# Order of the first transfers, of the memory's low rows, of the last head's split and of the passage from the up to the down projection

## The edit

Five parts of the kernel change. (1) SyncE issues the load of slabs 4 and 5 before the loads of the index weights and of the constants; the store of the transposed rows is issued two tiles later, and the distance product, its evacuation and the waits for the constants move from tile 3 to tile 6. (2) At the memory stage VectorE splits the memory's first low rows before slab 32's low part, not after it. (3) In the last head GpSimd copies three of the four quarters of the output projection's high rows (two before), ScalarE one (two before); the low quarter 0 is made before the gate's sum, the waits are by quarter, and the output projection's first two tiles end one after the other instead of interleaved. (4) ScalarE makes the high parts of two weight slabs before it waits for the stores of the last head's state, not one. (5) The last four tiles of the up projection (and of the query projection) are unrolled; the last tile of the up projection takes the low rows last and signals when the high rows are read; the high rows of the down projection's second part lie where only these were, and the wait for the last gated tile before the down projection goes away on TensorE.

```diff
--- before
+++ after
@@ -373,7 +373,7 @@
         top[0] = BASE + FT * T
         conv_new = take(FT, 18)
         part = DOWN_K * T
-        y_hi = [alias("y_high0", arena_at + 4 * X_AT, DOWN_K, T)] + [alias(f"y_high{j}", arena_at + 4 * (top[0] + (j - 1) * part), DOWN_K, T) for j in range(1, R)]
+        y_hi = [alias("y_high0", arena_at + 4 * X_AT, DOWN_K, T)] + [alias(f"y_high{j}", arena_at + 4 * (top[0] + i * part), DOWN_K, T) for j, i in ((1, 1), (2, 0), (3, 2))]
         y_lo = [alias(f"y_low{j}", arena_at + 4 * (BASE + j * part), DOWN_K, T) for j in range(R)]
         assert top[0] + (R - 1) * part <= ARENA
         a_ext = take(2, SEQ + 2 + DB * (DT + 2))
@@ -494,10 +494,12 @@
 
             for j in range(R):
                 sp.dma_start(ring[:, j], w_in[:, :, O_IQ + j * P:O_IQ + (j + 1) * P]).then_inc(slab_ready[j], 16)
-            sp.dma_start(w_ik[:, :, 0:64], w_in[:, :, O_IK:O_IK + 64]).then_inc(N.extra_loaded, 16)
-            sp.dma_start(w_ik[:, :, 64:80], w_in[:, :, O_IW:O_IW + 16]).then_inc(N.extra_loaded, 16)
-            sp.dma_start(consts[:, 2 * P:NCONST], const_dram[:, 2 * P:NCONST]).then_inc(N.const_loaded, 16)
-            stretch(B_IQ + R, 4, w_in, O_IQ + R * P)
+            for n in range(R, 2 * R):
+                slab(B_IQ + n, n % R, w_in[:, :, O_IQ + n * P:O_IQ + (n + 1) * P])
+                if n == R + 1:
+                    sp.dma_start(w_ik[:, :, 0:64], w_in[:, :, O_IK:O_IK + 64]).then_inc(N.extra_loaded, 16)
+                    sp.dma_start(w_ik[:, :, 64:80], w_in[:, :, O_IW:O_IW + 16]).then_inc(N.extra_loaded, 16)
+                    sp.dma_start(consts[:, 2 * P:NCONST], const_dram[:, 2 * P:NCONST]).then_inc(N.const_loaded, 16)
             stretch(B_K, 8, w_in, O_K)
             stretch(B_QQ, 16, w_in, O_Q)
             for w, s0 in ((A["w_xk"], B_MEM), (A["w_xv"], B_MEM + 16)):
@@ -644,7 +646,6 @@
                             low_part(j, q)
                     for j in range(2):
                         high_part(j, 3)
-                    for j in range(2):
                         for q in range(2, 4):
                             low_part(j, q)
 
@@ -658,7 +659,7 @@
 
             def project_split(s0, tiles, lo, split, count):
                 if s0 == B_OUT:
-                    hi_ready = lambda q: pe.wait_ge(N.in_hi, IN_OUT + max(q + 1, 3))
+                    hi_ready = chunk_waits(N.in_hi, IN_OUT)
                 else:
                     hi_ready = chunk_waits(N.in_hi, IN_XO)
                 by_chunks(s0, 2, lo, hi_ready, chunk_waits(split, count - 4))
@@ -804,7 +805,7 @@
 
             for n in range(2, B_K):
                 tile(n)
-                if n == 3:
+                if n == 6:
                     pe.wait_ge(N.rel_loaded, 16)
                     pe.wait_ge(N.const_loaded, 16)
                     mm(bank(7)[0:H, 0:NDIST], rel_sb[0:NB, :], const("dist", NB), start=True, stop=True)\
@@ -1134,10 +1135,16 @@
                 for j in range(R):
                     pe.wait_ge(N.bank_free, s0 + FREE + (j + 1 if j < 2 else R + j - 1))
                     three_products(j, R + n0 + j + 1, h_lo, N.h_low, KD * (i + 1)).then_inc(N.slab_used, 1)
-                with pe.Fori(2, tiles // R) as it:
+                last_pass = tiles // R - 1
+                with pe.Fori(2, last_pass) as it:
                     for j in range(R):
                         pe.wait_ge(N.bank_free, it * R + s0 + j + FREE - 1)
                         three_products(j, it * R + n0 + j + 1, h_lo, N.h_low, KD * (i + 1)).then_inc(N.slab_used, 1)
+                for j in range(R):
+                    closes = i == 1 and j == R - 1
+                    pe.wait_ge(N.bank_free, last_pass * R + s0 + j + FREE - 1)
+                    three_products(j, last_pass * R + n0 + j + 1, h_lo, N.h_low, KD * (i + 1), chunks=closes,
+                                   read=N.x_read if closes else None).then_inc(N.slab_used, 1)
 
             project_split(B_OUT, 16, zq_lo, N.in_lo, 8)
             norm_sums(0)
@@ -1263,7 +1270,6 @@
                           ident[0:16, 0:16])
             last.then_inc(N.conv_T, 1)
             first_tiles(B_UP, 1, IN_UP, 2 * FT)
-            pe.wait_ge(N.y_done, FT)
             with pe.Fori(0, KD // 2) as it:
                 for e in range(2):
                     pe.wait_ge(N.bank_free, it * 2 + B_DOWN + e + FREE - 1)
@@ -1383,8 +1389,6 @@
             st.then(V.tensor_tensor(t0_, l0, l1, ALU.max))
             st.then(V.tensor_tensor(t1_, l0, t0_, ALU.subtract))
             V.tensor_tensor(t2_, l1, t0_, ALU.subtract).then_inc(N.small_in, 1)
-            dve.wait_ge(N.setup_mm, 3)
-            V.tensor_copy(dist_sb[0:H, :], bank(7)[0:H, 0:NDIST]).then_inc(N.setup_evac, 1)
             low(5)
             dve.wait_ge(N.small_out, 2)
             st.then(V.tensor_tensor(t0_, t1_, t2_, ALU.add))
@@ -1404,6 +1408,8 @@
             dve.wait_ge(N.side_high, 1)
             V.tensor_tensor(w_ik_lo, w_ik, w_ik_hi.bitcast(FP32), ALU.subtract).then_inc(N.side_low, 1)
             low(7)
+            dve.wait_ge(N.setup_mm, 3)
+            V.tensor_copy(dist_sb[0:H, :], bank(7)[0:H, 0:NDIST]).then_inc(N.setup_evac, 1)
             dve.wait_ge(N.small_out, 3)
             dve.wait_ge(N.small_in, 5)
             refine(small[:, 27:29], small[:, 11:13], small[:, 35:37]).then_inc(N.small_in, 1)
@@ -1513,13 +1519,12 @@
             for n in range(29, B_MEM):
                 low(n)
 
-            low(B_MEM)
             for q in range(4):
                 c = slice(4 * q, 4 * q + 4)
                 dve.wait_ge(N.side_high, q + 2)
                 V.tensor_tensor(m_lo[:, c], mT[:, c], m_hi[:, c].bitcast(FP32), ALU.subtract).then_inc(N.side_low, 1)
-                if q == 0:
-                    low(B_MEM + 1)
+                if q < 2:
+                    low(B_MEM + q)
 
             def memory_out(n):
 
@@ -1597,7 +1602,7 @@
             def out_low(q):
 
                 c = slice(4 * q, 4 * q + 4)
-                dve.wait_ge(N.in_hi, IN_OUT + max(q + 1, 3))
+                dve.wait_ge(N.in_hi, IN_OUT + q + 1)
                 V.tensor_tensor(zq_lo[:, c], zq[:, c], x_hi[:, c].bitcast(FP32), ALU.subtract).then_inc(N.in_lo, 1)
 
             slab_low(B_HG + 1, 1)
@@ -1681,6 +1686,8 @@
                     .then_inc(N.aT_ready, 1)
                 low(4)
 
+                if last_head:
+                    out_low(0)
                 dve.wait_ge(N.gate_log, k1)
                 V.tensor_tensor(gate[:, 1], gate[:, 1], gate[:, 2], ALU.add).then_inc(N.gate_sum, 1)
 
@@ -1701,8 +1708,7 @@
                     V.tensor_scalar(osq, bank(7)[:, 0:T], -0.5 / P, -0.5 * EPS, ALU.mult, ALU.add).then_inc(N.v_ready, 1)
 
                 if last_head:
-                    for q in range(2):
-                        out_low(q)
+                    out_low(1)
                     variance()
                     dve.wait_ge(N.gate_ready, k1)
                     st.did(V.tensor_tensor(gate[:, 0], gate[:, 0], zq[:, NHG - 1], ALU.mult))
@@ -1941,10 +1947,10 @@
             conv_gate(FT // 2 - 1, 0, True)
             down_low(0, 0, 0)
             down_low(0, 0, 1)
+            st.then(V.memset(sqacc, 0.0))
             conv_gate(FT // 2 - 1, 1, False)
             y_low(1, slice(0, Y_CUT))
             y_low(1, slice(Y_CUT, DOWN_K))
-            st.then(V.memset(sqacc, 0.0))
             y_low(2, slice(0, DOWN_K))
             down_low(0, 0, 2)
             y_low(3, slice(0, DOWN_K))
@@ -2004,8 +2010,9 @@
             st.then(F(small[:, 16:19], small[:, 8:11], ACT.Ln))
             F(small[:, 24:27], small[:, 16:19], ACT.Exp, scale=-0.5).then_inc(N.small_out, 1)
             act.wait_ge(N.setup_evac, 1)
-            act.wait_ge(N.x_evac, 12)
             for f in range(KD):
+                if f % 4 == 0:
+                    act.wait_ge(N.x_evac, 9 + f // 4)
                 F(x_raw[:, f], xT[:, f], ACT.Copy, scale=G_PRE_MIX[:, f:f + 1]).then_inc(N.rows_act, 1)
 
             def slab_high(j, ready):
@@ -2042,12 +2049,12 @@
 
             act.wait_ge(N.slab_used, 2)
             act.dma_start(m_rows, mem_rows_of).then_inc(rows_loaded[3], 16)
-            act.dma_start(xt_dram, xT).then_inc(N.xT_saved, 16)
             tile(2, iqT[:, 2])
             act.wait_ge(N.small_in, 4)
             F(sqbuf[:, 0, 16:48], sqbuf[:, 0, 16:48], ACT.Exp).then_inc(N.small_out, 1)
             tile(3, iqT[:, 3])
             tile(4, iqT[:, 4])
+            act.dma_start(xt_dram, xT).then_inc(N.xT_saved, 16)
             act.wait_ge(rows_loaded[3], 16)
             for m in range(2):
                 F(junk_m, m_rows[:, m], ACT.Square, accum_out=small[:, 3 + m:4 + m]).then_inc(N.sumsq_done, 1)
@@ -2246,9 +2253,10 @@
                     n = s0 + f + 2
                     b = f % 2 if f not in (2, 3) else 4 + f
                     act.wait_ge(N.slab_used, s0 + f + 1)
-                    if f < 2:
+                    if f == 0:
                         slab_high(n % R, 16 * (n // R + 1))
```

(23 more changed lines are left out.)

## The program it belongs to

```python
def trunk_layer(x, p, lb, dsa_fn, hgrn_fn, mem_k, mem_v, conv_buf):
    h = rms_norm(x, p['g_pre_mix'])
    z = jnp.einsum('btd,de->bte', h, p['w_in'])
    ...
    o_a = dsa_fn(q, k, v, iq, iw, ik)            # sparse attention with an indexer
    ...
    o_b = rms_norm(o_b, ...) * jax.nn.silu(hg)   # 16 heads of a gated linear recurrence
    u = jax.nn.sigmoid(ga) * o_a + jax.nn.sigmoid(gb) * o_b
    x = x + rms_norm(jnp.einsum('bte,ed->btd', u, p['w_out']), p['g_post_mix'])
    h = rms_norm(x, p['g_pre_x'])
    x = x + rms_norm(cross_attend(h, p['w_xq'], mem_k, mem_v, p['w_xo']), p['g_post_x'])
    h = rms_norm(x, p['g_pre_ffn'])
    y, new_buf = conv_ffn(h, conv_buf, p['w_up'], p['conv_w'], p['conv_b'], p['w_down'])
    return x + rms_norm(y, p['g_post_ffn']), ...

def mem_kv(mem, g_mem, w_xk, w_xv):              # keys and values of 256 memory tokens
    m = rms_norm(mem, g_mem)
    return jnp.einsum('bmd,de->bme', m, w_xk), jnp.einsum('bmd,de->bme', m, w_xv)
```

## Baseline

| | |
|---|---|
| time, median of 3 runs | 2738.08 us (2737.63 to 2738.76) |
| profiled execution, its own time | 2744.46 us |
| span of the profiled execution | 2742.7 us, granted clock 0.994 on average |
| TensorE matmuls busy | 2687.5 us (98%) |
| VectorE busy | 1600.9 us (58%) |
| ScalarE busy | 1076.1 us (39%) |
| GpSimd busy | 205.9 us (8%) |
| chain that ended last, share of TensorE | 92% (VectorE 3%, DMA 2%, ScalarE 1%) |

### Profiler output for the unedited kernel

One profiled execution on the slowest core, in us unless ns is written; L12 is line 12 of the kernel. 1 busy time (PEld: TensorE's weight loads), 2 busy tenths in 40 slices (PEclk: granted clock), 3 DMA queues, 4 the chain that ended last, 5 costly groups with the idle time before them and its releaser, 6 DMA issues.

```text
span 2742.7 us, 49474 instructions
## 1 busy us (share of the span) xinstructions
PE 2687.5 (98%) x20118; PEld 2556.5 (93%) x20118; DVE 1600.9 (58%) x2383; ACT 1076.1 (39%) x1358; POOL 205.9 (8%) x294
## 2 busy tenths in 40 slices
PE   7999999999999999999999999999999999999998
PEld 6999787899999999999989969999999999999997
DVE  5564564476777767777546334485655555653334
ACT  4333445444444444444334234342332233343324
POOL 0102311111111111111100000000000000000000
PEclk9999999999999999999999999999999999999999
DMA  9646756765656555555464694555555555445554
GB/s 288 174 130 156 216 164 205 234 186 148 162 146 163 147 148 158 151 157 152 139 199 124 218 392 111 143 163 152 153 146 146 152 152 144 137 138 149 152 151 146
DMA packets 693461, 458.64 MB, mean 167 GB/s; under 512 B 13646, under 2 KB 661422, under 8 KB 687342
## 3 DMA queue, kind: packets, MB, share of 16 engines
q1 hardware_dynamic: 681008, 414.25, 53.3%
q0 software_dynamic: 8608, 28.06, 3.6%
q10 hardware_dynamic: 3712, 14.35, 1.4%
HBM read 429.91 MB, written 26.72 MB: 166 GB/s over the span
## 4 chain that ended last, share of the span: by engine, by line
PE 92%; DVE 3%; DMA 2%; ACT 1%; SPq 1%; issue 1%; POOL 0%; DVEq 0%; ACTq 0%
PE psum L594 20%; PE psum L599 20%; PE psum L596 20%; PE psum L851 4%; PE psum L1278 4%; PE psum L1279 4%; PE psum L1280 4%; PE psum L856 2%; PE psum L993 1%; PE psum L996 1%; PE psum L989 1%; PE psum L1158 1%; DMA ring<-in_w_in 1%; PE psum L1005 1%; PE psum L1043 1%; SPq L496 1%
## 5 line engine op out<-in xcount | busy, mean ns | idle before, releaser
L594 PE MATMUL psum<-x_high,w_high 128*128 128x320 f32 x3808 | 1128.2, 312 | 8.0 <-ACT arena L2035 4.6
L596 PE MATMUL psum<-h_low,w_high 128*128 128x320 f32 x3328 | 980.6, 309 | 0.0
L1325 DVE TENSOR_TENSOR w_low<-ring,w_high 128x2048 fp32r<-128x2048 f32 x292 | 676.2, 2316 | 329.3 <-ACT w_high L2015 328.7
L2015 ACT ACTIVATE w_high<-ring 128x2048 fp32r<-128x2048 f32 x294 | 561.7, 1911 | 687.5 <-PE psum L599 557.0
L594 PEld LDWEIGHTS psum<-x_high,w_high 128*128 128x128 f32 x3808 | 715.0, 188 | 14.2 <-ACT arena L2035 5.4
L596 PEld LDWEIGHTS psum<-h_low,w_high 128*128 128x128 f32 x3328 | 626.2, 188 | 1.6
L599 PE MATMUL psum<-x_high,w_low 128*128 128x320 f32 x3808 | 597.4, 309 | 0.0
L599 PEld LDWEIGHTS psum<-x_high,w_low 128*128 128x128 f32 x3808 | 568.4, 188 | 0.0
L1278 PE MATMUL psum<-y_high,w_down_high 128*128 128x320 f32 x704 | 217.9, 310 | 3.3 <-DVE w_low L1935 1.7
L1280 PE MATMUL psum<-y_high,w_low 128*128 128x320 f32 x704 | 216.3, 307 | 0.0
L1279 PE MATMUL psum<-y_low,w_down_high 128*128 128x320 f32 x704 | 216.2, 307 | 0.0
(11 more groups left out here) (425 smaller groups left out, 2830.1 us busy)
## 6 DMA issues: line engine op xcount, KB each, us to landing
ring<-in_w_in SPq DMA_DIRECT2D x128, 1024.0 KB, 5.8
ring<-in_w_up SPq DMA_DIRECT2D x88, 1024.0 KB, 5.7
ring<-in_w_down SPq DMA_DIRECT2D x64, 704.0 KB, 4.7
ring<-in_w_xk SPq DMA_DIRECT2D x16, 1024.0 KB, 5.9
ring<-in_w_xv SPq DMA_DIRECT2D x16, 1024.0 KB, 5.2
ring<-in_w_out SPq DMA_DIRECT2D x16, 1024.0 KB, 5.8
ring<-in_w_xq SPq DMA_DIRECT2D x16, 1024.0 KB, 6.0
ring<-in_w_xo SPq DMA_DIRECT2D x16, 1024.0 KB, 5.9
```

The source lines that it names most:

```text
L594: mm(out, w_hi[:, j % 2, k, :], x_hi[:, k, :], start=k == 0, stop=False)
L596: mm(out, w_hi[:, j % 2, k, :], lo[:, k, :], start=False, stop=False)
L1325: V.tensor_tensor(w_lo[:, j], ring[:, j], w_hi[:, j % 2].bitcast(FP32), ALU.subtract).then_inc(N.slab_lo, 1)
L2015: F(w_hi[:, j % 2], ring[:, j], ACT.Copy).then_inc(N.slab_hi, 1)
```

## Expected

TensorE has matmuls under way for 98% of the span, so only stalls at stage borders and what follows them can shrink: 6.5 + 6.4 + 2.3 + 2.1 = 17.3 us, 2738.1 - 17.3 = 2720.8 us, range 2715 to 2730.

## On the chip

The kernel needs nearly the same time, 0.25% less.

| | before | changed |
|---|---|---|
| median | 2738.82 us (19 runs) | 2733.41 us (19 runs) |
| lowest to highest | 2737.43 to 2744.01 us | 2731.52 to 2735.21 us |
| ratio, 95% interval | | 0.9975 (0.9969 to 0.9981) |
| profiled execution, its own time and its span | 2744.46 us, 2742.7 us | 2734.28 us, 2732.5 us |

The account below looks back on a forecast made before the run.

Parts of the forecast that it names:

- First transfers: Tile 4's 4.6 us wait for its slab goes, with about half of 4.4 us at clock 0.50: 6.5 us.
- two stalls that the forecast calls the longest: TensorE's stalls at tile 4 (4.6 us) and before the first memory product (4.4 us), followed by clock 0.50 and 0.53.
- its way to the other side: Slabs 6 and 7 late, a 10 us stall, new last-head stalls: 2745 us; chance 0.03 for slower by over 0.2%.
- Memory: Before the first memory product, 3.6 us of the 4.4 us wait and 2.8 us of low clock go: 6.4 us.
- the high part of the slab ends last: At the memory's first product, slab 32's high part sets the end; some 0.8 us of wait stay.
- so short a stall leaves the clock alone: After the memory's remaining stall the clock stays up, saving nearly half of 6.0 us at clock 0.53: 2.8 us.
- Last head: GpSimd relieves ScalarE, the low quarter fills idle time, tile 3's weights skip the state's stores: about 2.3 us.
- the low quarter fills idle time: In the last head, the low quarter takes otherwise idle time; part of that stage's 2.3 us.
- Up to down: Around waits of 1.7 and 1.6 us, high rows start some 2.5 us earlier, VectorE's low chain stays: 2.1 us.

## Review

### Why the prediction was wrong

It forecast a gain of 17.3 us, to 2720.8 us with a range of 2715 to 2730; measured were 2733.41 us, a gain of 5.4 us between the medians. The direction was right; 11.9 us of the sum were not there. The main cause is the first of its four terms: 6.5 us for the first transfers, which are worth nothing in the median.

**First transfers: forecast 6.5 us, measured none.** The step was: tile 4 waits 4.6 us for its slab and then runs at half clock; load the slab earlier, and both go. (The wait of 4.6 us and half of the 4.4 us at half clock make 6.8 us, not 6.5.) The trace showed just that, but for an execution of 2744.46 us when the median was 2738.08 us, and what lay between the two was this stall with the half clock behind it, 6.4 us, less 1.4 us by which the same execution had started quicker. With the old order put back into the changed kernel, slab 4 arrived at 44.6 us, before it is needed at about 50 (52.7 us in the profiled execution of before), and the stretch from tile 4 to the index keys took 30.94 us, not 37.35. By time the new order alone made 2739.3 us of the 2738.9 us of before, ratio 1.0000 (0.9991 to 1.0009), and putting the old one back left the changed kernel at 2733.3 us (2733.4 with the new). The step that failed is taking the profiled execution for the usual one, although the table of the kernel before had both numbers. The two stalls that the forecast calls the longest are so only among the places that change: a wait of 6.8 us at the start (6.6 in the changed kernel) and one of 6.0 us before the high rows of a later stage are longer.

Nor is the new order free where the old one brings slab 4 in time: the stretch takes 31.81 us, 0.9 more than 30.94. Slab 4's load waits until slab 0 is used, and the index weights and constants behind it on the same queue wait too, so that the DMA engines' share was 0.37 and 0.41 in two stretches between 25 and 40 us (1.08 and 1.07 with the old order), and later slabs came late; ScalarE, held up by them, got late to the memory's rows, for which TensorE waited 1.1 us. With the two loads of the index weights put in front of slab 4 again, that wait was gone and the stretch took 30.53 us. The forecast had this as its way to the other side, at 10 us; it exists, at a tenth of that. What the new order does bring is fewer late executions: 6 of 26 of the kernel before took over 2743 us, some 5.6 us more than the others, but none of 19 of the changed kernel and none of 11 with the new order alone lay 2 us over its median; with the old order put back into the changed kernel one of 11 lay 6.1 us over. In the one trace of a late execution slab 4 came late since ScalarE's two large transfers, the memory's rows and a store, began when less of it was through; beside them SyncE's queue brought 0.18 MB in 10 us. A second trace of a late execution was not seen. Against the 20 executions that were not late (median 2738.2 us) the new order alone, at 2739.3 us, is a loss of some 1 us (0.7 us between the means).

**Memory: forecast 6.4 us, measured 3.6 us in the two traces.** The mechanism was right: the low rows first takes VectorE's 2.29 us for the slab out of the way, and TensorE's wait falls from 4.4 to 1.9 us. The failing step was that the high part of the slab ends last, with 0.8 us left. What ended last was ScalarE's evacuation of the last query tile (its copy out of the accumulator bank), whose bank the first memory product writes, and it stood behind another high quarter. With the evacuation moved ahead of that quarter alone, the wait was 0.9 us and the kernel took 2732.3 us. The second failing step follows from it, that so short a stall leaves the clock alone: behind the remaining 1.9 us the clock fell to its half level in two of four traces with that wait, which made the stretch 7.23 and 7.25 us instead of 5.68 and 5.67. With 0.9 us it did not fall in either of two traces.

**Last head: forecast 2.3 us, measured a loss of 0.5 us.** The step was that the low quarter fills idle time of VectorE. It does not: put ahead of the gate's sum, it starts only when GpSimd has made the high quarter and ends 3.8 us after the last tile's end (1299.9 to 1303.7 us), while the gate's sum could have run from 1301.6 us, when ScalarE had made what it waits for. The exponential of the gates, the squares and TensorE's sum over them come after it, and TensorE waited 2.8 us there instead of 0.5, and ran the next 3.5 us at a granted clock of 0.51. The other parts of the change in this stage did bring what was forecast: with the low quarter moved behind the gate's sum and nothing else altered, the stretch took 45.43 us, against 48.31 as changed and 47.79 before, so 2.4 us of gain. Together with the memory's evacuation the kernel then took 2729.2 us (2729.1 to 2729.5), 4.2 us under the changed one.

**Up to down: forecast 2.1 us, measured 2.3 us.** This term was right as far as the traces show; no run changed this part alone. The high rows start while the last tile still takes its low rows (2396.9 us, with those products under way until 2397.9 us), and TensorE's waits there fall from 3.3 to 1.2 us; VectorE's chain of low parts sets the end as before.

**The clock near the start** was no part of the forecast. The profiled execution of before had full clock there, and every other trace half clock for some microseconds; the stretch up to matmul 214 was 1.1 to 1.5 us longer in six of them and 3.1 in one. It came with either order of the first transfers; whether the kernel before usually has it is open, as it has one trace only.

So for the usual execution the sum is -0.7 (first transfers, 31.81 + 43.44 against 30.94 + 43.65 us) + 3.6 to 5.1 (memory, without and with full clock) - 0.5 + 2.3 = 4.7 to 6.2 us, and 5.4 us were measured between the medians, 4.8 us from the executions of the kernel before that were not late.

### What to carry to other kernels

Compare the time of the profiled execution with the median before a stall in it is priced: where they differ by as much as the stall, look for it in a second execution first. When an instruction is put into an engine's idle time, ask whether what it waits for comes before what the next instruction waits for; if not, it holds that one up, however short it is. Where two queues share the DMA engines, ask which has the larger packets, and how much of the other's transfer is through before they start. A load moved ahead on an in-order queue takes its own wait along, and all behind it stand while it waits.

### What the runs showed of the hardware

The same instructions in the same order brought slab 4 from issue to landing in 14.4 us in one execution and 22.2 us in another, with several large transfers under way at once. Beside ScalarE's large transfers (8 KB a packet and more) SyncE's queue of 512-byte packets moved as many packets, 359 against 356 in 10 us, but 0.18 MB against 4.12.

VectorE and GpSimd slowed each other down. Of the four low quarters of the changed kernel one overlapped GpSimd's copies, and took 2.51 us against 1.48 for the shortest; the three copies took 4.90 us, where with the low quarter later they took 3.90 (1.24 each for the undisturbed ones). The profile's summary of the low quarters in the changed kernel (count: shortest, median and longest in ns, first and last start):

```profile
L1606 DVE TENSOR_TENSOR zq_low<-arena,x_high x4: 1478/1488/2509, 1301.2 to 1315.3; 128x1280 fp32r<-128x1280 f32 x4
```

By the Trainium skill, "SBUF — State Buffer", section "Terms", the two engines share one pair of ports, which one instruction holds for its whole length while the other engine is blocked; that the overlapping instruction is about 1.0 us longer, near the length of one copy, agrees with it.

A stall of 2.8 us in the last head was followed by half clock in all four traces that have it, and none of 0.9 us at the memory was, in two traces; 1.9 us at the memory gave either, half clock in two traces and full clock in two.
